# Second normalisation moved into the expert loop, with partial sums scattered and gathered per expert

## The chip, the cores and the metric

The kernel runs on one core of one Trainium2 chip. The metric is the device time of one execution in microseconds, the median of a few runs. TensorE (PE) multiplies matrices, VectorE (DVE) and ScalarE (ACT) work on its outputs, GpSimd (POOL) does small operations and issues the DMAs whose rows are picked by an index list, and SyncE (SP) issues all others.

## What is computed

Two layers of a decoder trunk run over T = 1032 tokens (1024 of a prompt, 8 samples) of width 1024, in float32. A layer is a mixer (windowed attention beside a short convolution), a layer normalisation, a mixture of experts and a second layer normalisation. Cut to the part that matters:

```python
xp = layer_norm(DEEPNORM_ALPHA * xp + mix, ln1_g[l], ln1_b[l])
xp = layer_norm(DEEPNORM_ALPHA * xp + hier_moe(xp, *moe_w), ln2_g[l], ln2_b[l])
# hier_moe: each token goes to exactly two of 32 experts
h = jax.nn.silu(xb @ w_gate[e]) * (xb @ w_up[e])
y = h @ w_down[e]     # times the token's gate, summed over its two experts
```

Each token thus gets two expert outputs, and its second normalisation needs both.

## The kernel before

**Stages of a layer.** The input projection runs over 18 tiles of weight columns; then come attention and output projection tile by tile of 128 tokens, then routing (which tokens go to which expert, worked out with comparisons on VectorE and small matmuls with one-hot matrices), then 32 experts one after the other, then the second normalisation over nine tiles of tokens (eight of 128 rows, one of 8). The first normalisation's output x1 is written to two tensors in DRAM: `xs1`, from which the experts gather, and `ytok`, onto which they add.

**The expert loop.** Experts 0 and 1 come first, with 128 rows of index list each; the other 30 are ordered by their number of tokens, so that experts 14 and 15 again have 128 rows, and the remaining 28 ("narrow") take turns with 96 rows (`MID`) and 64 rows (`HALF`). Index entries without a token point out of bounds, and the DMA skips them. What does not fit would go to a spill branch, which these inputs do not take. For expert e the steps are:
- GpSimd gathers its tokens' rows of x1 (`gather`, L1813), 4 KB each, into one of two buffers.
- TensorE turns them (`gathered`, L840); ScalarE and VectorE copy halves out (`xg_evict`).
- `gate_up` (L857 for the last 32 rows of a 96-row expert, L869 and L871 for narrow ones, L865 for full ones), silu on ScalarE (L1142), product with gate on VectorE (`hidden`, L1598 and L1606).
- `hidden_turned` (L882, L891) and `down` (L912 and L914, L919, or L906), copied to `ys` by ScalarE (L1165) and VectorE (L1621).
- GpSimd's `scatter` (L1830) adds the rows of `ys` onto `ytok` by a DMA that accumulates. It waits for the scatter of the expert before it to land, since both may hit one row.

TensorE's order is gate_up(e), first half of hidden_turned(e), gathered(e+1), second half, down(e). SyncE loads an expert's weights, 2 MB each for gate, up and down, as the buffers (three for gate and up, two for down) come free: the loads for gate and up of e+3 when gate_up(e) is done, that for down of e+2 when down(e) is done.

**After the loop** SyncE waits for both scatter semaphores and reads `ytok` into nine tiles (L501). VectorE makes the statistics of a tile (L1707, L1710), shifts the tile before it (L1714) and finishes it (L1717), with the inverse root of the variance from GpSimd in between (L1907, L1908). SyncE writes each tile to `y_all` (L511); TensorE of the next layer turns it (L540) and begins to project (L551).

`sem` counters carry all dependences: `wait_ge` blocks the engine's own queue in order, so whatever stands behind a waiting instruction waits too. `settle` only marks that a wait has passed.

## Time and profile before

| | us |
|---|---|
| median of 3 runs | 2217.98 |
| lowest and highest | 2217.72, 2220.22 |
| profiled execution | 2221.0 |
| its span | 2219.2 |
| TensorE busy | 2058.5 |
| VectorE busy | 704.0 |
| ScalarE busy | 382.3 |
| GpSimd busy | 298.3 |

The span goes from the first to the last instruction of the profiled execution. TensorE's mean granted clock in it is 0.956 of full speed. A busy time is a sum over stages that have different limits, so each stage is read by itself below. "Landing" is the time from a DMA's issue to the arrival of its last data. In the rows, q0 is the queue of GpSimd's DMAs and q1 that of SyncE's.

### The profile page before, as it was taken

The numbers are of one execution on the slowest core, as the hardware profiler recorded it, in microseconds if no ns is written. First come the engines' busy times: TensorE is split into PE (matmuls) and PEld (weight loads), VectorE is DVE, ScalarE is ACT, GpSimd is POOL, SyncE is SP. The second block draws the span as 40 slices with busy tenths as digits, with TensorE's granted clock in tenths as the row PEclk, the third lists the DMA queues.
The fourth block names the chain that finished last, engine by engine and source line by source line (L and its number), as shares of the span: only waits on it lengthen the run. The fifth ranks groups of instructions, "written<-read, shape, count | busy, mean of one in ns | idle before, by whom it ended". The sixth has DMA issues, their size and how long they took to land.

```text
span 2219.2 us, 31577 instructions
## 1 busy us (share of the span) xinstructions
PE 2058.5 (93%) x12532; PEld 1233.7 (56%) x12532; DVE 704.0 (32%) x1370; ACT 382.3 (17%) x984; POOL 298.3 (13%) x312
## 2 busy tenths in 40 slices
PE   8999999989999999989599999999999989998990
PEld 5666655566555655545366666555765546544550
DVE  4412166671111111111482123767411111111116
ACT  2001123301211111111110111332011111211110
POOL 1200011111111111111331000110011111110104
PEclk9999999999999999989799999999899999998995
DMA  6610013358999999999434110223689999999964
GB/s 226 182 39 29 19 42 116 133 199 317 366 379 383 402 366 382 375 378 345 170 115 115 38 39 11 90 79 130 262 340 367 381 390 380 376 377 372 380 260 158
DMA packets 75368, 527.44 MB, mean 238 GB/s; under 512 B 14554, under 2 KB 23642, under 8 KB 50290
## 3 DMA queue, kind: packets, MB, share of 16 engines
q1 hardware_dynamic: 62162, 491.52, 57.5%
q0 software_dynamic: 13056, 33.84, 6.2%
q8 instruction: 104, 1.70, 0.3%
q14 instruction: 46, 0.38, 0.0%
HBM read 486.21 MB, written 54.60 MB: 244 GB/s over the span
## 4 chain that ended last, share of the span: by engine, by line
PE 88%; DVE 5%; issue 4%; ACT 1%; DMA 1%; POOL 0%; DVEq 0%; SPq 0%; POOLq 0%
PE ps L570 19%; PE ps L869 18%; PE ps L912 10%; PE ps L710 9%; PE ps L865 5%; PE ps L857 5%; PE ps L551 4%; PE ps L840 3%; PE ps L906 2%; PE ps L919 2%; PE ps L891 2%; PE ps L754 1%; PE ps L800 1%; PE ps L657 1%; PE ps L681 1%
## 5 line engine op out<-in xcount | busy, mean ns | idle before, releaser
L570 PE MATMUL ps<-arena 128*128 128x344 f32 x1440 | 421.1, 453 | 0.0
L871 PE MATMUL ps<-arena 128*64 128x256 f32 x1792 | 418.1, 389 | 0.0
L869 PE MATMUL ps<-arena 128*64 128x256 f32 x1792 | 418.0, 389 | 0.0
L570 PEld LDWEIGHTS ps<-arena 128*128 128x128 f32 x1440 | 272.0, 190 | 142.9 <-issue 3.6
L869 PEld LDWEIGHTS ps<-arena 128*64 128x64 f32 x1792 | 237.0, 135 | 164.7 <-issue 23.6
L912 PE MATMUL ps<-arena 128*64 128x512 f32 x448 | 241.4, 689 | 54.7 <-issue 54.6
L914 PE MATMUL ps<-arena 128*64 128x512 f32 x448 | 241.8, 690 | 0.0
L871 PEld LDWEIGHTS ps<-arena 128*64 128x64 f32 x1792 | 236.4, 134 | 0.0
L1830 POOL DMA_INDIRECT ytok<-arena,gidx x64 | 94.0, 1468 | 986.6 <-ACT arena L1165 374.2
L1606 DVE SCALAR_TENSOR_TENSOR arena<-ps,gates,arena 64x256 f32<-64x256 f32 (+1 forms) x128 | 61.1, 477 | 475.2 <-ACT arena L1142 475.2
L710 PE MATMUL ps<-arena 128*128 128x512 f32 x448 | 195.9, 594 | 4.8 <-ACT arena L1090 4.8
L912 PEld LDWEIGHTS ps<-arena 128*64 128x64 f32 x448 | 65.5, 157 | 178.6 <-issue 176.2
L1621 DVE COPY arena<-ps 64x512 f32<-64x512 f32 (+1 forms) x64 | 44.3, 693 | 354.5 <-PE ps L919 204.3
L710 PEld LDWEIGHTS ps<-arena 128*128 128x128 f32 x448 | 84.0, 190 | 107.2 <-issue 107.2
L1142 ACT ACTIVATE arena<-ps 64x256 f32<-64x256 f32 (+1 forms) x128 | 48.8, 381 | 428.5 <-PE ps L871 320.2
L865 PE MATMUL ps<-arena 128*128 128x256 f32 x512 | 117.7, 389 | 1.7 <-ACT arena L1128 1.7
L865 PEld LDWEIGHTS ps<-arena 128*128 128x128 f32 x512 | 95.9, 188 | 24.7 <-issue 3.5
L857 PE MATMUL ps<-arena 128*32 128x256 f32 x1792 | 107.3, 389 | 0.0
L1012 ACT COPY arena<-ps 128x344 f32<-128x344 f32 x90 | 40.0, 444 | 361.3 <-PE ps L570 324.3
L551 PE MATMUL ps<-arena 128*128 128x344 f32 x288 | 88.6, 464 | 5.6 <-ACT arena L1018 5.6
L857 PEld LDWEIGHTS ps<-arena 128*32 128x32 f32 x1792 | 54.5, 108 | 61.6 <-issue 22.8
L1254 DVE SCALAR_TENSOR_TENSOR arena<-arena,sinT 32x344 f32<-32x344 f32 x120 | 75.7, 631 | 28.2 <-ACT arena L1012 16.5
(243 smaller groups left out, 2079.9 us busy)
## 6 DMA issues: line engine op xcount, KB each, us to landing
arena<-in_w_gate SPq DMA_DIRECT2D x64, 2048.0 KB
arena<-in_w_up SPq DMA_DIRECT2D x64, 2048.0 KB
arena<-in_w_down SPq DMA_DIRECT2D x64, 2048.0 KB
arena<-in_w_in SPq DMA_DIRECT2D x36, 512.0 KB, 3.5
arena<-out_y_all SPq DMA_DIRECT2D x16, 512.0 KB, 3.5
xs<-arena SPq DMA_DIRECT2D x16, 512.0 KB, 2.7
ytok<-arena SPq DMA_DIRECT2D x16, 512.0 KB, 3.6
arena<-ytok SPq DMA_DIRECT2D x16, 512.0 KB, 7.5
```

The source lines that it names most:

```text
L551: last = mm(ps[:, c, 0:CH], wring[:, c, k * P:(k + 1) * P], xT[:, k, ch * CH:(ch + 1) * CH], start=(k == 0), stop=(k == KD - 1))
L570: last = mm(ps[:, 3 * half + ch, 0:CH], wring[:, slot, k * P:(k + 1) * P], xT[:, k, ch * CH:(ch + 1) * CH], start=(k == 0), stop=(k == KD ...
L710: last = mm(ps[0:rows, 6 + n, :], mix[:, k, 0:rows], wo[:, k, n * 512:(n + 1) * 512], start=(k == 0), stop=(k == KD - 1))
L840: last = tr(ps[:, k // 4, (k % 4) * P:(k % 4) * P + rows], xg_by_row[slot][0:rows, k], ident[0:rows, 0:rows])
L857: last = mm(ps[QUART * t:QUART * (t + 1), 5, 0:256], xgT[:, slot, k, HALF:MID], w[slot3][q][:, k], start=(k == 0), stop=(k == KD - 1))
L865: last = mm(ps[:, 2 + q, at_c:at_c + 256], xgT[:, slot, k], w[slot3][q][:, k], start=(k == 0), stop=(k == KD - 1))
L869: mm(ps[HALF:P, 2 + q, 0:256], xgT[:, slot, k, 0:HALF], wg_half[slot3][q][:, k], start=(k == 0), stop=(k == KD - 1))
L871: last = mm(ps[0:HALF, 2 + q, 0:256], xgT[:, slot, k, 0:HALF], wu_half[slot3][q][:, k], start=(k == 0), stop=(k == KD - 1))
L912: mm(ps[0:HALF, 6, :], hT[:, f, 0:HALF], wd[slot][:, f, 0:512], start=(f == 0), stop=(f == FD - 1))
L914: last = mm(ps[HALF:P, 7, :], hT[:, f, 0:HALF], wd[slot][:, f, 512:DM], start=(f == 0), stop=(f == FD - 1))
L1254: last = v.scalar_tensor_tensor(rot[to, i % 2], ztmp[of, r % 3, cols], 2.0 * (q % 2) - 1, sinT[of, cols], ALU.mult, ALU.mult)
L1830: g.indirect_dma_start(out=a["ytok"][0], out_offset=bass.IndirectOffsetOnAxis(ap=gidx[0:rows, col:col + 1], axis=0), in_=ys[0:rows, slot], ...
```

## The change

**What is new.** Each token has a first and a second visit: the earlier and the later of its two experts. When expert e is done, `summed(e)` on VectorE adds `ys` to a buffer. For a token's first visit the buffer holds x1, as it was gathered for the expert. For its second visit `part_gather(e)` has overwritten the row by the partial sum from `ytok`. `part_scatter(e)` writes the sums of first visits to `ytok` by a plain scatter, without accumulation. The sums of all rows are normalised at once, and `final_scatter(e)` writes those of second visits to `y_all`. Rows that do not take part have indices out of bounds. `part_gather(e)` waits for `part_scatter(e-1)` to have landed.

**Order on the engines.** VectorE does statistics right after the sum, and `shifted(e-1)` and `normalised2(e-1)` together behind `xg_evict(e+1)`, ahead of `y_evict(e)`. GpSimd has per expert part_gather, final_scatter, gather (now of e+3, into four buffers), part_scatter and the inverse root. The two new lists of indices come from one more pass in the routing: 18 matmuls on TensorE behind gate_up(0) (`visits`), with preparation on VectorE (10 operations) and four small ones after it. The order of experts 0 and 1 is now fixed.

**What goes.** The accumulating scatter, the nine reads of `ytok`, `statistics2` and `normalised2` over nine tiles (L1707 to L1717), their inverse roots (L1907, L1908) and the nine writes of `y_all`. Before layer 1, SyncE reads `y_all` into nine tiles once all final scatters have landed; the first weights of layer 1's projection are loaded ahead of that.

The core of the diff:

```diff
+        xgs = [lnp[:, 0], lnp[:, 1], xg[:, 0], xg[:, 1]]
...
-                sp.wait_ge(s["sc_out0"], 16 * (NE // 2) * (l + 1))
-                sp.wait_ge(s["sc_out1"], 16 * (NE // 2) * (l + 1))
-                settle(sp, s["sp_passed"])
-                for t in range(NT):
-                    sp.dma_start(xin[t][0:tile_rows(t)], a["ytok"][0, t * P:t * P + tile_rows(t), :]
-                                 ).then_inc(s[f"l2_in{t}"], 16)
...
-                    sp.dma_start(a["y_all"][l + 1, t * P:t * P + tile_rows(t), :], xin[t][0:tile_rows(t)]
-                                 ).then_inc(s["x2_out"], 16)
...
+                if l < DEPTH - 1:
+                    for t in range(NT):
+                        sp.dma_start(xin[t][0:tile_rows(t)], a["y_all"][l + 1, t * P:t * P + tile_rows(t), :]
+                                     ).then_inc(s[f"l2_in{t}"], 16)
...
+                def visits():
+                    pe.wait_ge(s["rk_visit"], BASE + l + 1)
+                    for k in range(2):
+                        for t in range(NT):
+                            last = mm(ps[:, 5, 256:256 + 2 * NE], slot_of(k, t),
+                                      block_visit[:, k, t].rearrange("p q n -> p (q n)"),
+                                      start=(k == 0 and t == 0), stop=(k == 1 and t == NT - 1))
+                    last.then_inc(s["rk_visited"], 1)
...
+                    if e == 0:
+                        visits()
...
+                        step.mark(v.scalar_tensor_tensor(visited[:, 1, k], visited[:, 0, k], spilled[:, 0:1],
+                                                         visited[:, 0, 1 - k], ALU.mult, ALU.add))
...
-                    dve.wait_ge(s["ys_free"], BASE + n + 1)
+                    dve.wait_ge(s[f"ln_out{slot}"], 16 * (NE // 2 * l + e // 2))
...
+                def summed(e):
+                    n = NE * l + e
+                    r, x = slice(0, rows_of(e)), xgs[e % NXG]
+                    dve.wait_ge(s["y_a"], BASE + n + 1)
+                    dve.wait_ge(s["y_d"], BASE + n + 1)
+                    if e:
+                        dve.wait_ge(s["part_in"], 16 * ((NE - 1) * l + e))
+                    else:
+                        dve.wait_ge(s["xg_mm"], BASE + n + 3)
+                    v.tensor_tensor(x[r], x[r], ys[r, e % 2], ALU.add).then_inc(s["sum_done"], 1)
+                    dve.wait_ge(s["sum_done"], BASE + n + 1)
+                    for h in range(2):
+                        step.mark(v.bn_stats(stat[r, 6 * h:6 * h + 6], x[r, h * 512:(h + 1) * 512]))
+                    step.wait()
+                    dve.wait_ge(s["l2_rstd"], BASE + n - 1)
+                    v.bn_aggr(mv[r, e % 2], stat[r]).then_inc(s["l2_stat"], 1)
+
+                def shifted(e):
+                    n = NE * l + e
+                    r, x = slice(0, rows_of(e)), xgs[e % NXG]
+                    dve.wait_ge(s["l2_stat"], BASE + n + 1)
+                    v.scalar_tensor_tensor(ys[r, e % 2], x[r], mv[r, e % 2, 0:1], lnp[r, 2], ALU.subtract, ALU.mult
+                                           ).then_inc(s["l2_shift"], 1)
+
+                def normalised2(e):
+                    n = NE * l + e
+                    r = slice(0, rows_of(e))
+                    dve.wait_ge(s["l2_shift"], BASE + n + 1)
+                    dve.wait_ge(s["l2_rstd"], BASE + n + 1)
+                    v.scalar_tensor_tensor(ys[r, e % 2], ys[r, e % 2], rstd[r, e % 2, 0:1], lnp[r, 3], ALU.mult, ALU.add
+                                           ).then_inc(s["l2_done"], 1)
...
+                for e in range(NE):
+                    rows = rows_of(e)
+                    hidden(e, rows, (e // 2 - (0 if e < 2 * EARLY_PAIRS + 2 else 1)) if rows == MID else None)
+                    ht_evict(e, rows)
+                    if e < NE - 1:
+                        xg_evict(e + 1, (e + 1) % 2, rows_of(e + 1))
+                    if e:
+                        shifted(e - 1)
+                        normalised2(e - 1)
+                    else:
+                        visit_rows()
+                    y_evict(e, e % 2, rows)
+                    summed(e)
+                shifted(NE - 1)
+                normalised2(NE - 1)
...
-                    if turn is not None:
-                        pool.wait_ge(s[f"sc_out{slot}"], 16 * (NE // 2 * l + turn))
-                        settle(pool, s["pool_passed"])
-                    pool.sem_inc(s["ys_free"], 1)
-                    pool.wait_ge(s["y_a"], BASE + n + 1)
-                    pool.wait_ge(s["y_d"], BASE + n + 1)
...
-                                         out_offset=bass.IndirectOffsetOnAxis(ap=gidx[0:rows, col:col + 1], axis=0),
-                                         in_=ys[0:rows, slot], in_offset=None, compute_op=ALU.add,
...
+                def part_gather(e):
                     n = NE * l + e
-                    if turn is not None:
-                        pool.wait_ge(s[f"sc_out{slot}"], 16 * (NE // 2 * l + turn))
-                        settle(pool, s["pool_passed"])
-                    pool.sem_inc(s["ys_free"], 1)
-                    pool.wait_ge(s["y_a"], BASE + n + 1)
-                    pool.wait_ge(s["y_d"], BASE + n + 1)
+                    rows = rows_of(e)
+                    pool.wait_ge(s["xg_mm"], BASE + n + 3)
+                    pool.wait_ge(s["part_out"], 16 * n)
                     settle(pool, s["pool_passed"])
-                    if turn_other is not None:
-                        pool.wait_ge(s[f"sc_out{1 - slot}"], 16 * (NE // 2 * l + turn_other))
-                        settle(pool, s["pool_passed"])
+                    g.indirect_dma_start(out=xgs[e % NXG][0:rows], out_offset=None, in_=a["ytok"][0],
+                                         in_offset=bass.IndirectOffsetOnAxis(ap=visit[0:rows, 0, e:e + 1], axis=0),
+                                         bounds_check=T - 1, oob_is_err=False).then_inc(s["part_in"], 16)
+
+                def part_scatter(e):
+                    rows = rows_of(e)
+                    pool.wait_ge(s["sum_done"], BASE + NE * l + e + 1)
+                    settle(pool, s["pool_passed"])
                     g.indirect_dma_start(out=a["ytok"][0],
-                                         out_offset=bass.IndirectOffsetOnAxis(ap=gidx[0:rows, col:col + 1], axis=0),
-                                         in_=ys[0:rows, slot], in_offset=None, compute_op=ALU.add,
-                                         bounds_check=T - 1, oob_is_err=False).then_inc(s[f"sc_out{slot}"], 16)
+                                         out_offset=bass.IndirectOffsetOnAxis(ap=visit[0:rows, 1, e:e + 1], axis=0),
+                                         in_=xgs[e % NXG][0:rows], in_offset=None,
+                                         bounds_check=T - 1, oob_is_err=False).then_inc(s["part_out"], 16)
+
+                def inverse(e):
+                    n = NE * l + e
+                    r = slice(0, rows_of(e))
+                    pool.wait_ge(s["l2_stat"], BASE + n + 1)
+                    settle(pool, s["pool_passed"])
+                    step.link(g.tensor_scalar(rstd[r, e % 2, 1:2], mv[r, e % 2, 1:2], EPS2, None, ALU.add))
+                    g.tensor_tensor(rstd[r, e % 2, 0:1], rstd[r, e % 2, 1:2], mhalf[r], ALU.pow).then_inc(s["l2_rstd"], 1)
+
+                def final_scatter(e):
+                    rows = rows_of(e)
+                    pool.wait_ge(s["l2_done"], BASE + NE * l + e + 1)
+                    settle(pool, s["pool_passed"])
+                    g.indirect_dma_start(out=a["y_all"].rearrange("l t d -> (l t) d"),
+                                         out_offset=bass.IndirectOffsetOnAxis(ap=rki[0:rows, e:e + 1], axis=0),
+                                         in_=ys[0:rows, e % 2], in_offset=None,
+                                         bounds_check=(DEPTH + 1) * T - 1, oob_is_err=False).then_inc(s[f"ln_out{e % 2}"], 16)
...
+                pool.wait_ge(s["rk_visited"], BASE + l + 1)
+                settle(pool, s["pool_passed"])
+                gather(2)
+                gather(3)
+                pool.wait_ge(s["visit_ready"], BASE + l + 1)
+                settle(pool, s["pool_passed"])
+                part_scatter(0)
+                inverse(0)
+                for e in range(1, NE):
+                    part_gather(e)
+                    final_scatter(e - 1)
+                    if e + 3 < NE:
+                        gather(e + 3)
+                    if e < NE - 1:
+                        part_scatter(e)
+                        inverse(e)
+                inverse(NE - 1)
+                final_scatter(NE - 1)
+                part_scatter(NE - 1)
```

**The order on GpSimd.** In the loop's steady part there were two rows per expert (`waits` names the semaphores), a gather at L1813 and an accumulating scatter at L1830:

```order
L1813 DMA arena<-xs,gidx 64x1024 [waits xg_mm]
L1830 DMA ytok<-arena,gidx 1032x1024 [waits sc_out1,y_a,y_d,sc_out0]
L1813 DMA arena<-xs,gidx 96x1024 [waits xg_mm]
L1830 DMA ytok<-arena,gidx 1032x1024 [waits sc_out0,y_a,y_d,sc_out1]
L1813 DMA arena<-xs,gidx 64x1024 [waits xg_mm]
```

After, a 64-row expert has six rows. Lines 1914, 1924, 1932, 1949 are gather, part_gather, part_scatter and final_scatter:

```order
L1924 DMA arena<-ytok,visit 64x1024 [waits xg_mm,part_out]
L1949 DMA out_y_all<-arena,rki 3096x1024 [waits l2_done]
L1914 DMA arena<-xs,gidx 96x1024
L1932 DMA ytok<-arena,visit 1032x1024 [waits sum_done]
L1942 TENSOR_SCALAR rstd<-mv 64x1 [waits l2_stat]
L1943 TENSOR_TENSOR rstd<-rstd,mhalf 64x1 [waits pool_step]
```

Between two scatters to `ytok` there are now a gather from `ytok` that waits for the first (`part_out`), a scatter to the output and the gather of x1.

**The order on VectorE**, a 64-row expert followed by the 96-row one after it, before:

```order
L1606 SCALAR_TENSOR_TENSOR arena<-ps,gates,arena 64x256 [waits ht_mm,silu] x2
L1613 COPY arena<-ps 128x2x64 [waits ht_mm]
L1589 COPY arena<-ps 128x512 [waits gu_mm,xg_mm]
L1621 COPY arena<-ps 64x512 [waits ys_free,dn_mm]
L1598 SCALAR_TENSOR_TENSOR sample_ws<-ps,sample_ws 64x256 [waits ht_mm,silu_q]
L1606 SCALAR_TENSOR_TENSOR arena<-ps,gates,arena 64x256 [waits ht_mm,silu] x2
L1613 COPY arena<-ps 128x2x64 [waits ht_mm]
L1589 COPY arena<-ps 128x4x64 [waits gu_mm,xg_mm]
L1621 COPY arena<-ps 64x512 [waits ys_free,dn_mm]
```

and after:

```order
L1690 SCALAR_TENSOR_TENSOR arena<-ps,gates,arena 64x256 [waits ht_mm,silu] x2
L1697 COPY arena<-ps 128x2x64 [waits ht_mm]
L1672 COPY arena<-ps 128x4x96 [waits gu_mm,xg_mm]
L1728 SCALAR_TENSOR_TENSOR arena<-arena,mv,lnp 96x1024 [waits l2_stat]
L1736 SCALAR_TENSOR_TENSOR arena<-arena,rstd,lnp 96x1024 [waits l2_rstd,l2_shift]
L1705 COPY arena<-ps 64x512 [waits ln_out1,dn_mm]
L1716 TENSOR_TENSOR arena<-arena 64x1024 [waits part_in,y_d,y_a]
L1719 BN_STATS stat<-arena 64x6 [waits sum_done]
L1719 BN_STATS stat<-arena 64x6
L1722 BN_AGGR mv<-stat 64x2 [waits l2_rstd,dve_step]
L1682 SCALAR_TENSOR_TENSOR sample_ws<-ps,sample_ws 64x256 [waits ht_mm,silu_q]
L1690 SCALAR_TENSOR_TENSOR arena<-ps,gates,arena 64x256 [waits ht_mm,silu] x2
```

The sum (L1716) waits for `part_in`, and the statistics and the next expert's `hidden` (L1682, L1690) stand behind it; the two passes (L1728, L1736) stand between the eviction of the next tokens (L1672) and that of the output (L1705).

## Rows read from the trace of the kernel before

**Rows 1.** The page: the span, and two rows of its 40 slices.
```profile
span 2219.2 us, 31577 instructions
...
PE   8999999989999999989599999999999989998990
...
DMA  6610013358999999999434110223689999999964
```

**Rows 2.** Chain of work, layer 1: start us, us, what (two spans of experts).
```profile
1639.00 3.76 PE ps L857 x64
...
1670.19 3.76 PE ps L857 x64
...
1780.72 5.91 issue
...
1840.08 14.71 PE ps L865 x64
...
1887.15 3.77 PE ps L857 x64
```

**Rows 3.** Windows: us, engines' busy (x), PEclk, DMA share, GB/s.
```profile
900.00:1000.00 100.00, 91.69 (x768) 49.48 (x762) 13.78 (x29) 16.68 (x44) 13.35 (x12) 0.91 0.99 378
```

**Rows 4.** DMA, 620 to 1040 us: queue rows; issues, count, median us to landing.
```profile
q1 hardware_dynamic: 10047, 146.33, 87.4%
q0 software_dynamic: 4621, 12.49, 12.0%
...
arena<-in_w_down SPq DMA_DIRECT2D x23, 2048.0 KB
...
ytok<-arena,gidx POOLq DMA_INDIRECT x23, 10.9
arena<-xs,gidx POOLq DMA_INDIRECT x23, 14.3
```

**Rows 5.** Indirect gather issued alone at 499.14 us, weights loading.
```profile
DMA to landing us min/median/max: 11.0/11.0/11.0
```

**Rows 6.** Last scatter of layer 0 at 1076.78 us, nothing else moving.
```profile
DMA to landing us min/median/max: 4.2/4.2/4.2
```

**Rows 7.** DMA queues, 1076 to 1081.2 us: that scatter's packets, MB, share.
```profile
q0 software_dynamic: 80, 0.16, 24.0%
```

**Rows 8.** Waits: who waited for whom, us in total, times, longest.
```profile
POOL ytok L1830 <- DMA ytok<-arena,gidx: 192.7, 20, 11.3
```

**Rows 9.** VectorE's timeline at the end of the program.
```profile
2169.09 0.69 DVE L1621 COPY arena<-ps 64x512 f32<-64x512 f32 x1 [3.30 <-PE ps L914]
2178.46 1.29 DVE L1707 BATCH_NORM_STATS2 stat<-arena 128x6 f32<-128x512 f32 x2 [8.68 <-DMA arena<-ytok]
2179.89 0.21 DVE L1710 BATCH_NORM_AGGREGATE mv<-stat 128x2 f32<-128x12 f32 x1
...
2181.77 1.23 DVE L1714 SCALAR_TENSOR_TENSOR arena<-arena,mv,lnp 128x1024 f32<-128x1024 f32 x1
...
2213.65 1.27 DVE L1717 SCALAR_TENSOR_TENSOR arena<-arena,rstd,lnp 8x1024 f32<-8x1024 f32 x1
```

**Rows 10.** GpSimd's timeline there.
```profile
2170.71 1.42 POOL L1830 DMA_INDIRECT ytok<-arena,gidx  x1 [9.67 <-DVE arena L1621]
...
2182.05 1.03 POOL L1907 TENSOR_SCALAR rstd<-mv 128x1 f32<-128x1 f32 x1 [0.73 <-DVE mv L1710]
2183.26 1.48 POOL L1908 TENSOR_TENSOR rstd<-rstd,mhalf 128x1 f32<-128x1 f32 x1 [0.18 <-POOL rstd L1907]
```

**Rows 11.** TensorE's timeline between the layers.
```profile
1074.52 0.59 PE L914 MATMUL ps<-arena 128*64 128x512 f32 x1
1090.22 1.97 PE L540 MATMUL ps<-ident,arena 128*128 128x128 f32 x8 [15.12 <-DVE arena L1717]
...
1101.42 2.06 PE L551 MATMUL ps<-arena 128*128 128x344 f32 x3 [1.19 <-ACT arena L1018]
```

**Rows 12.** TensorE's timeline, routing of layer 0.
```profile
467.85 3.32 PE L794 MATMUL ps<-arena 128*128 128x64 f32 x28
```

272 lines of the change are left out of this document (152 added, 120 removed).

## The prediction

> **What bounds the kernel now.** I read the slices first. In the two expert stages TensorE and the DMA engines are both at nine tenths or more, and there are two holes, one between the layers and one after the last expert [rows 1]. Then I read the chain of waits through layer 1's experts. A pair of narrow experts (96 and 64 rows) takes 1670.19 - 1639.00 = 31.2 us while TensorE is not held up, which is 15.6 us an expert. Later pairs have stalls of up to 5.9 us before the down projection, put down to "issue" [rows 2]. In such a stretch the DMA engines are busy 0.99 of the time [rows 3], so those stalls are weights that come late. The 28 narrow experts of layer 1 run from 1639.00 to 1840.08 and from 1887.15 to the last output copy at 2169.09 [rows 2, 9]: 201.1 + 281.9 = 483 us, 17.25 us each. I take layer 0 to be the same. From 620 to 1040 us, with the queues full, the weights of 23 experts were asked for [rows 4], so 420 / 23 = 18.3 us is what an expert costs when the DMA engines set the pace.
>
> After the last expert TensorE has no more work: the output copy starts at 2169.09 and the span ends at 2219.2 [rows 1, 9], 50.1 us of scatter, reading back and nine tiles of normalisation. Between the layers TensorE ends at 1075.1 and begins projecting at 1101.42 [rows 11].
>
> **The end of the program: a gain of 35 us.** After the change only the last expert's rows are left. From the rows at the end: output copy 0.69, sum about 1.23 (its nearest row is the pass of the same width), statistics and gap 1.43, aggregate 0.21 and 0.1, the inverse root on GpSimd 1.03 + 1.48 + 0.2 (the shift of 1.23 lies beside it), second pass 1.27 [rows 9, 10]. That is 7.7 us. The final scatter then lands after about 4.2 [rows 6], and the partial scatter behind it on the same queue about 1.5 later; with a last wait of 1 or so the end stands some 15 us after 2169.1. So 50.1 - 15 = 35 us go. Bounds: 30 (a scatter as slow as 9) and 37.
>
> **Between the layers: a gain of 4 us.** The same 7.7 + 4.2 + 0.3 us bring the last scatter to 1087.3. The hidden states are then read back from y_all, nine tiles; today the first statistics of tile 0 start 2178.46 - 2170.71 - 4.2 = 3.5 us after the scatter's landing [rows 6, 9, 10], so the first transposes start at about 1090.8, against 1090.22 now [rows 11]. But three tiles are there at once, where now one comes every 4 us: 3 x 1.97 + 1.2 (the eviction) brings the projections to 1097.9 instead of 1101.42. About 4 us, between 0 and 6. So almost nothing of the normalisation's 36 us on VectorE was exposed here.
>
> **The new index work: 10 us.** TensorE gets 18 matmuls of 64 columns ahead of the first expert's transposes; 14 of them (28 records) took 3.32 us [rows 12], so 18 take 4.3. VectorE's preparation for them, five passes over 576 columns, ends before gate_up(0) of 14.7 us does [rows 2], and costs nothing. Three small steps before rk_done and one matmul add about 1. 5.3 us a layer, 10.6 in all; if the weights are what is waited for later, half of it is absorbed.
>
> **VectorE and GpSimd in the expert loop: covered as work.** VectorE gets 1.23 + 1.43 + 0.3 + 1.23 + 1.27 = 5.5 us an expert [rows 9] beside the 2.4 of 17.25 that it is busy now (13.78 of 100 us [rows 3]). GpSimd, now at 2.3, gets two more DMA issues at 1.42 and the inverse root's 2.5 [rows 10], 5.3 us. As work both fit. What counts is whom VectorE waits for.
>
> **The serial chain per expert: a loss of 143 us.** part_gather(e) waits until part_scatter(e-1) has landed; summed(e) on VectorE waits until part_gather(e) has landed; part_scatter(e) waits for summed(e). Whatever the engines do, no expert can be faster than this ring: sum, landing of a scatter, landing of a gather. Behind the waiting sum on VectorE stands hidden(e+1), for which TensorE's transposes and the down projection wait. Today there is one landing per expert in such a ring: scatter waits for scatter, 20 times visibly and up to 11.3 us [rows 8], and it fits in 17.25. The second landing is the new thing.
>
> Its price is not in the trace in this form. Below: with nothing moving, a scatter with accumulation lands 4.2 us after its issue [rows 6]; two such and a sum, 1.8 + 4.2 + 4.2 = 10.2, would be hidden. Above: among the weight loads a scatter takes 10.9, a gather behind it 14.3 [rows 4], together 1.8 + 25.2 = 27.0. The nearest rows are the scatter's 10.9 and a gather alone among weight loads, 11.0 [rows 5]. Plain writes need no reading of the destination and half of the rows are skipped, so I take 1.9 off the first and 1.0 off the second: 9.0 + 10.0 + 1.8 (sum and four semaphore steps) = 20.8. Skipped rows are not free: the last scatter of 64 rows moved 0.16 MB, 40 rows of 4 KB, in 80 packets, so each skipped row and each completion is a packet too [rows 7]. A weight packet is 146.33 MB / 10047 = 14.6 KB, and a queue-0 packet among them seems to take its turn behind one. That makes the second correction: final_scatter(e-1) and gather(e+3) enter the queue between one part_gather and the next part_scatter, and a gather behind a scatter today costs 14.3 + 1.8 - 10.9 = 5.2 us of the queue [rows 4]. It adds up to 2. The third goes the other way: once the period is above 18.3 the DMA engines idle for part of it, and what falls there is nearer to 4.2: at a period of 20, a twelfth of it idle, and some 2 to 3 us of the ring shorter. Together I take a period of **19.8 us**. 56 x (19.8 - 17.25) = 143 us. The four full experts (23.5 us each) stay as they are.
>
> The Trainium skill ("DMA: Bandwidth & Descriptors", Anatomy of one DMA) prices a GpSimd-issued DMA at 2.0 us plus its bytes at 436 GB/s. By that, some 32 rows of 4 KB would be 2.3 us, the ring under 7, and the loss nothing (the first rival). The trace speaks against it where weights flow: 10.9 and 11.0 [rows 4, 5]. The same page (Queues, rings and completion order) says that an engine changes between queues packet by packet, which is how I read the 14.6 KB above.
>
> **The sum.** 2219.2 + 143 + 10.6 - 35 - 4 = 2333.8 for the span. The median of the runs, 2218.0, lies 1.2 below the profiled span, so **2333 us**. With periods of 18.3 to 21 the same sum gives 2249 to 2401.
>
> **Rivals.**
> The ring is hidden. If both landings are shorter than I take them, below 15.5 us together, the weights go on setting the pace, and only the ends count: 2219.2 - 39 + 10.6 - 1.2 = 2190, and perhaps 5 less, since an accumulation now costs the DMA engines more than a plain row. For it: the 4.2 of rows 6, and that the first twelve narrow experts are not at the DMA limit all the time. Against it: rows 4 and 5. It decides at a ring of 17.25 us. 16%.
> Gain and loss cancel: a period of 17.8, 56 x 0.55 = 31 us, gives 2220. 4%.
> Queue 0 itself is the limit. Four DMAs an expert at up to 5.2 us of queue each, and the hole between the two landings, come to 21.5 or more: 56 x 4.25 = 238, 2219.2 + 238 - 28.4 - 1.2 = 2428. For it: today's two already give 12.0% of all DMA time for 8% of the bytes [rows 4]. Against it: skipped rows carry no data. It decides where the gather of x1, behind two others, delays the next partial scatter by more than 2 us. 12%.
> The change doing nothing of what it says, for instance the spill branch being taken, has no sign in the trace, which shows no instruction of that branch. No chance of its own.
>
> **How the numbers follow.** My forecast 68%, hidden 16%, cancelled 4%, queue limit 12%. The measurement tells 0.2% (4.4 us) from no change. Faster 17%, same 4%, slower 79%. The range 2185 to 2400 takes in half and more of the hidden case; outside stay some 6% below it, 10% of the queue limit's case and 4% of the forecast's own tail.
>
> **What would show it.** The waits: VectorE's sum on the DMA of part_gather, some 2 to 5 us per expert. The partial scatter and gather landing at 8 to 11 us each. Sums following each other by 19 to 20 us. The DMA share in the stages down from 0.99 to about 0.9. TensorE idle before its hidden transposes or the down projection, with its granted clock lower there. The tail from the last down projection to the end about 15 us, the first projection of layer 1 some 22 us after the last of layer 0's experts. If the sum never waits for the DMA, the ring is hidden and I am wrong by 140 us; if the partial scatter's landing grows to 12 or more, the queue is the limit.

## The result, and the profile after

The changed kernel takes 2332.1 us, the median of 4 runs (2322.15 to 2346.55), against 2217.85 us for the kernel before on the same chip. The ratio is 1.0521, with a 95% interval of 1.0462 to 1.0581: slower by 5%. The prediction was 2333 us.

The page of the changed kernel: span and two rows of the 40 slices (tenths busy).

```profile
span 2333.7 us, 32496 instructions
...
PE   8999999999888898787779999999999799978886
...
DMA  6511022378999898898326110213789989889882
```

The last slice, empty on TensorE in the kernel before [rows 1], is filled now, and in both expert stages nines have turned into sevens and eights on TensorE and the DMA engines. One hundred microseconds of layer 0's experts, with the columns of [rows 3]:

```profile
900.00:1000.00 100.00, 85.15 (x688) 45.11 (x687) 38.04 (x57) 15.96 (x41) 24.02 (x30) 0.88 0.91 341
```

Neither resource that was nearly full before is so now: the DMA share went from 0.99 to 0.91 and TensorE's busy time from 91.69 to 85.15 us of 100, with its granted clock going from 0.91 to 0.88. VectorE went from 14 to 38 us of 100, far from its limit. So something waits, and the view of waits says for what (us in total, times, longest):

```profile
DVE arena L1716 <- DMA arena<-ytok,visit: 218.5, 25, 14.0
...
DVE lnp L1716 <- DMA lnp<-ytok,visit: 192.0, 23, 13.7
...
PE ps L938 <- issue: 93.5, 16, 9.8
```

L1716 is the sum; 48 of its 64 instances wait for the gather of partial sums, 8.6 us each. The third line is `hidden_turned` (L938) on TensorE. It needs the hidden states, which VectorE makes behind the waiting sum.

**The ring, step by step.** VectorE's timeline around three narrow experts; in brackets stand the idle time before an instruction and what ended it:

```profile
700.00 1.22 DVE L1716 TENSOR_TENSOR lnp<-lnp,arena 96x1024 f32<-96x1024 f32 x1 [6.18 <-DMA lnp<-ytok,visit]
...
710.38 0.69 DVE L1705 COPY arena<-ps 64x512 f32<-64x512 f32 x1 [1.44 <-PE ps L961]
...
722.00 1.22 DVE L1716 TENSOR_TENSOR lnp<-lnp,arena 64x1024 f32<-64x1024 f32 x1 [10.93 <-DMA lnp<-ytok,visit]
```

GpSimd's timeline there:

```profile
702.12 0.94 POOL L1932 DMA_INDIRECT ytok<-lnp,visit  x1 [9.59 <-DVE lnp L1716]
...
713.10 1.05 POOL L1924 DMA_INDIRECT lnp<-ytok,visit  x1 [8.99 <-issue]
714.46 0.96 POOL L1949 DMA_INDIRECT out_y_all<-arena,rki  x1 [0.30 <-issue]
715.73 0.99 POOL L1914 DMA_INDIRECT lnp<-xs,gidx  x1 [0.31 <-issue]
...
724.11 0.93 POOL L1932 DMA_INDIRECT ytok<-lnp,visit  x1 [7.39 <-DVE lnp L1716]
```

Read them together: sum at 700.00; partial scatter issued 2.1 us later, at 702.12; it lands 10.1 us after its issue, and 0.9 us after that the partial gather goes out, at 713.10; 8.9 us later the next sum can start, at 722.00. That is 22.0 us for one expert. The output it waits to be summed with had been copied at 711.1, so VectorE stood still for 10.93 us. TensorE is held up in its turn: VectorE makes the hidden states from 702.80 on, behind the sum of 700.00 and its statistics, and TensorE's next instruction comes after 4.30 us of idle time:

```profile
703.38 0.42 PE L938 MATMUL ps<-ident,arena 64*128 64x64 f32 x2 [4.30 <-issue]
```

Over all experts whose sum waits in this way, the three parts (sum to issue of the partial scatter, from there to the issue of the partial gather, from there to the next sum) are 2.1 + 9.6 + 10.2 = 21.9 us in layer 0 (22 experts) and 2.1 + 9.7 + 9.1 = 20.9 in layer 1 (26 experts). The landing of the partial scatter is 8.7 us of the second part in both layers; the rest is the step from its landing to the gather's issue. The other experts come sooner, down to 16 us, and the last of a layer 11 us after the one before it.

Where the 114.5 us between the spans of 2219.2 and 2333.7 went, from the starts of the same instructions in both traces:

| stretch | predicted | measured |
|---|---|---|
| 28 narrow experts of layer 0: 483.8 to 564.4 (17.28 to 20.16 each) | +71.5 | +80.5 |
| 28 narrow experts of layer 1: 483.0 to 554.0 (17.25 to 19.79 each) | +71.5 | +71.0 |
| index work: start of layer 0's experts +1.6, first pairs +3.8 and +3.9 | +10.6 | +9.3 |
| the other pairs of full experts | 0 | -1.0 |
| last output copy of layer 0 to the 49th matmul (two records each) of layer 1's projection: 63.6 to 55.2 | -4 | -8.4 |
| mixer of layer 1 | 0 | -1.9 |
| last output copy to the end: 50.1 to 15.0 | -35 | -35.1 |

### The profile page after: what moved, and what is told of

Its sections match the earlier page's. It is cut to its first block, busy times and chain, and to the rows that moved or that the text cites. A ratio compares the mean times of both kernels' runs of the same rounds, so it can differ in the third digit from the quotient of the medians.

```text
span 2333.7 us, 32496 instructions
## 1 busy us (share of the span) xinstructions
PE 2102.4 (90%) x12608; PEld 1248.7 (54%) x12608; DVE 967.1 (41%) x1706; ACT 382.5 (16%) x984; POOL 412.5 (18%) x530
## 4 chain that ended last, share of the span: by engine, by line
PE 86%; issue 8%; DVE 4%; ACT 1%; POOL 1%; DMA 0%; DVEq 0%; SPq 0%; POOLq 0%
PE ps L605 18%; PE ps L916 17%; PE ps L959 11%; PE ps L745 8%; PE ps L912 5%; PE ps L904 5%; PE ps L586 4%; PE ps L887 3%; PE ps L953 2%; PE ps L966 2%; PE ps L938 2%; PE ps L789 1%; PE ps L692 1%; PE ps L716 1%; PE ps L575 1%
## 5 line engine op out<-in xcount | busy, mean ns | idle before, releaser
L605 PE MATMUL ps<-arena 128*128 128x344 f32 x1440 | 421.1, 453 | 0.0
L916 PEld LDWEIGHTS ps<-arena 128*64 128x64 f32 x1792 | 237.1, 135 | 164.7 <-issue 24.4
L959 PE MATMUL ps<-arena 128*64 128x512 f32 x448 | 264.0, 744 | 0.0
L961 PE MATMUL ps<-arena 128*64 128x512 f32 x448 | 263.9, 744 | 0.0
L918 PEld LDWEIGHTS ps<-arena 128*64 128x64 f32 x1792 | 236.3, 134 | 0.1
L959 PEld LDWEIGHTS ps<-arena 128*64 128x64 f32 x448 | 71.0, 171 | 146.6 <-issue 141.4
L938 PE MATMUL ps<-ident,arena 64*128 64x64 f32 (+1 forms) x256 | 56.6, 310 | 95.4 <-issue 93.5
L1716 DVE TENSOR_TENSOR arena<-arena 96x1024 f32<-96x1024 f32 (+2 forms) x32 | 39.1, 1220 | 224.5 <-DMA arena<-ytok,visit 218.5
L1705 DVE COPY arena<-ps 64x512 f32<-64x512 f32 (+1 forms) x64 | 44.3, 693 | 186.5 <-PE ps L966 111.1
L1716 DVE TENSOR_TENSOR lnp<-lnp,arena 96x1024 f32<-96x1024 f32 (+2 forms) x32 | 39.0, 1220 | 198.5 <-DMA lnp<-ytok,visit 192.0
L938 PEld LDWEIGHTS ps<-ident,arena 64*128 64x128 f32 (+1 forms) x256 | 41.0, 206 | 117.6 <-issue 112.2
L1690 DVE SCALAR_TENSOR_TENSOR arena<-ps,gates,arena 64x256 f32<-64x256 f32 (+1 forms) x128 | 57.5, 472 | 104.2 <-ACT arena L1191 103.3
```

The source lines that it names most:

```text
L605: last = mm(ps[:, 3 * half + ch, 0:CH], wring[:, slot, k * P:(k + 1) * P], xT[:, k, ch * CH:(ch + 1) * CH], start=(k == 0), stop=(k == KD ...
L916: mm(ps[HALF:P, 2 + q, 0:256], xgT[:, slot, k, 0:HALF], wg_half[slot3][q][:, k], start=(k == 0), stop=(k == KD - 1))
L918: last = mm(ps[0:HALF, 2 + q, 0:256], xgT[:, slot, k, 0:HALF], wu_half[slot3][q][:, k], start=(k == 0), stop=(k == KD - 1))
L938: last = tr(ps[:, 4 + q, (f % 2) * P:(f % 2) * P + live], hid_by_row[0:live, q, f % 2], ident[0:live, 0:live])
L959: mm(ps[0:HALF, 6, :], hT[:, f, 0:HALF], wd[slot][:, f, 0:512], start=(f == 0), stop=(f == FD - 1))
L961: last = mm(ps[HALF:P, 7, :], hT[:, f, 0:HALF], wd[slot][:, f, 512:DM], start=(f == 0), stop=(f == FD - 1))
```

## The experiments

Ten kernels ran. "Period" below is the mean time of a narrow expert, (last output copy - that of expert 1 - 46.1 for the full pair) / 28. Before it is 17.3 us, after 20.15 in layer 0 and 19.8 in layer 1.

### nochain: the gather no longer depends on the scatter

```diff
-                    pool.wait_ge(s["part_out"], 16 * n)
+                    if l == 0:
+                        pool.wait_ge(s["part_out"], 16 * n)
...
-                    g.indirect_dma_start(out=xgs[e % NXG][0:rows], out_offset=None, in_=a["ytok"][0],
+                    g.indirect_dma_start(out=xgs[e % NXG][0:rows], out_offset=None, in_=a["ytok"][0] if l == 0 else a["xs1"],
...
                     final_scatter(e - 1)
+                    if l == 1:
+                        pool.wait_ge(s["part_out"], 16 * (NE * l + e))
```

> In layer 1 alone the gather of partial sums reads the array of the layer's inputs instead of the array of partial sums, and so waits for no scatter; the wait for the scatter's landing comes after it, ahead of the next gather. It leaves out, in layer 1, the adding of the first expert's part (the second normalisation sees a wrong row); instructions, bytes and passes stay. Theory (the ring scatter, landing, gather, landing, sum sets the period): the sums of layer 1's narrow experts come 17.3 to 18.2 us apart instead of 19.8, the total is 2332 - 28 x 1.6 to 28 x 2.5, 2262 to 2290 us, and layer 0 stays at 20.2 us. Rival (the extra passes, instructions on GpSimd or traffic on queue 0 set the period): within 10 us of 2332.

Measured: 2269.9 us (ratio 1.0227, 1.0203 to 1.0252). Layer 1's period fell to 17.8 us, 55 us in all; layer 0, untouched, had 19.75 in the profiled run, 11 us less in all than in the changed kernel's. That is how far two runs of this loop lie apart: in the five profiled runs that leave layer 0 as it is, its period goes from 19.75 to 20.3. Windows of layer 1, after and then nochain:

```profile
1780.00:2160.00 380.00, 330.49 (x2518) 185.05 (x2518) 142.57 (x215) 57.35 (x147) 91.47 (x113) 0.91 0.91 346
```
```profile
1780.00:2160.00 380.00, 353.77 (x2818) 199.57 (x2811) 160.69 (x240) 61.94 (x160) 99.23 (x124) 0.95 1.00 375
```

The dependence of one landing on the other is what held the experts back: with the same instructions and bytes the DMA engines are full again and the clock is back at 0.95. The sum still waits here, for one landing (5.3 us each, 23 times in layer 1), which is now nearly as long as the weights take.

### novec: almost no second normalisation on VectorE

```diff
-                        step.mark(v.bn_stats(stat[r, 6 * h:6 * h + 6], x[r, h * 512:(h + 1) * 512]))
+                        step.mark(v.bn_stats(stat[r, 6 * h:6 * h + 6], x[r, h * 512:h * 512 + (512 if l == 0 else 8)]))
...
-                    v.scalar_tensor_tensor(ys[r, e % 2], x[r], mv[r, e % 2, 0:1], lnp[r, 2], ALU.subtract, ALU.mult
+                    w = DM if l == 0 else 8
+                    v.scalar_tensor_tensor(ys[r, e % 2, 0:w], x[r, 0:w], mv[r, e % 2, 0:1], lnp[r, 2, 0:w], ALU.subtract, ALU.mult
...
```

(the same width in `normalised2`)

> In layer 1 alone the statistics, the shift and the second pass read and write 8 columns instead of 1024 (it leaves out the second normalisation of nearly all columns in layer 1); the sum, the waits and all transfers stay. Theory (ring): VectorE has 6 us of idle time ahead of each copy of outputs, so the period stays at 19.8 us and the total is within 10 us of 2332, with 2 to 3 us off the tail of the layer. Rival (VectorE's passes delay the next copy of outputs and so everything): layer 1 loses up to 3.5 us for each of 28 experts, about 2235 to 2260 us.

Measured: 2331.4 us (1.0501, 1.0473 to 1.0530), no difference from the changed kernel that the intervals show; layer 1's period is 19.7, and its end is 3 us shorter. VectorE's busy time between 1780 and 2160 us fell from 142.57 to 82.16 us:

```profile
1780.00:2160.00 380.00, 322.89 (x2502) 183.53 (x2498) 82.16 (x208) 56.34 (x145) 89.00 (x111) 0.92 0.90 341
```

The passes that the change is about cost nothing where they stand. The rival falls.

### nofinal: the third transfer without its rows

```diff
-                    rows = rows_of(e)
+                    rows = 2 if l == 1 and e < NE - 2 else rows_of(e)
```

(in `final_scatter`)

> In layer 1 alone the scatter of finished rows carries 2 rows instead of 64 or 96 for experts 0 to 29 (it leaves out nearly all rows of that layer's output); waits and order stay. Theory (the ring is made of two landings, and this transfer stands in front of the scatter of partial sums for part of the time): each landing shorter by 0 to 1 us, layer 1's period 19.8 to 18.0 at most, total 2282 to 2332 us, likeliest 2315. Rival (the bytes on queue 0 set the period): the queue has a third less to move, 2250 us or less.

Measured: 2318.4 us (1.0459, 1.0402 to 1.0517). Layer 1's period was 19.1, with 20.3 in layer 0 of the same run. So this transfer lengthens the ring by some 0.7 us an expert, not much more than the 0.6 by which the unchanged loop differs between runs. In layer 1 the partial scatter's mean landing over all experts went from 8.0 to 7.3 us. In the turns in which the sum waits, though, the gather's part rose from 9.1 to 9.5 us at the same time, and the ring went from 20.9 to 20.5. The rival, that queue 0's bytes set the period, falls.

### thin_weights: the ring without the weight traffic

```diff
+                    k = slice(0, KD if l == 0 else 1)
-                    sp.dma_start(wg[slot], a["w_gate"][l, e].rearrange("(p k) f -> p k f", p=P)
+                    sp.dma_start(wg[slot][:, k], a["w_gate"][l, e].rearrange("(p k) f -> p k f", p=P)[:, k]
```

(the same for `wu`; for `wd` with FD = 4 in place of KD = 8)

> The changed kernel; in layer 1 each load of gate and up weights brings an eighth of its bytes and each load of down weights a quarter (it leaves out most of layer 1's weights, whose places keep older values). Every wait, sum and indirect transfer stays. Theory (the landings of 9 to 10 us come from the weight traffic beside them, as the tail's 3 us with no such traffic say): landings in layer 1 fall to 3 to 4 us, the ring to 8 to 10 us, and the period to what TensorE has to do for one expert, 15.5 to 16.5 us, for a total of 2332 - 28 x 3.3 to 28 x 4.3, 2210 to 2240 us. Rival (an indirect transfer takes 9 us by itself): layer 1 stays at 19.8 us and the total at 2332.

Measured: 2221.5 us (1.0018, 0.9995 to 1.0041), with a period of 15.9 us in layer 1 and 19.9 in layer 0. The view of DMA, 1780 to 2160 us (packets, MB, share; median us from issue to landing):

```profile
q1 hardware_dynamic: 9792, 23.60, 20.2%
q0 software_dynamic: 9154, 15.56, 14.4%
...
ytok<-arena,visit POOLq DMA_INDIRECT x12, 3.2
...
ytok<-lnp,visit POOLq DMA_INDIRECT x10, 3.5
```

The same scatters that in this window take 7.2 and 9.3 us beside the full loads land in 3.2 and 3.5 us here. The sum waits for its DMA 4 times in layer 1 in place of 26. TensorE alone sets the pace:

```profile
1780.00:2160.00 380.00, 379.90 (x3143) 224.90 (x3141) 175.87 (x260) 68.66 (x179) 109.40 (x135) 1.00 0.35 104
```

It is busy for 379.9 of 380 us at the full clock. The loads here are both fewer and in smaller pieces, so this run shows that the landings are made long by the weight loads, not by which property of them.

### after_split2 and after_split4: the same loads in smaller pieces

A DMA of weights reads 16 KB in one piece for each partition. Split in four (`KD // 4`; the waits count 64 in place of 16), or in two with `KD // 2` and 32:

```diff
-                    sp.dma_start(wg[slot], a["w_gate"][l, e].rearrange("(p k) f -> p k f", p=P)
-                                 ).then_inc(s[f"wg_in{slot}"], 16)
...
+                    for dst, w, done in ((wg[slot], "w_gate", f"wg_in{slot}"), (wu[slot], "w_up", f"wu_in{slot}")):
+                        src = a[w][l, e].rearrange("(p k) f -> p k f", p=P)
+                        for i in range(0, KD, KD // 4):
+                            sp.dma_start(dst[:, i:i + KD // 4], src[:, i:i + KD // 4]).then_inc(s[done], 16)
...
```

> Each load of an expert's gate, up or down weights is issued as four DMAs of a quarter of the rows' elements (4 KB in one piece instead of 16 KB); everything else is the changed kernel. Theory (ring with landings of 9 to 10 us because each small transfer takes its turn behind long pieces of the weight loads): landings fall to 5 to 7 us, the ring to 12 to 16 us, below what the weights need for one expert, and the total to 2180 to 2230 us. Rival (landings are long because the DMA engines are 90% busy whatever the size of a piece, or because of the fixed cost of an indirect transfer): landings stay at 9 to 10 us and the total within 15 us of 2332.

> The changed kernel with each weight load issued as two DMAs with pieces of 8 KB. Theory (the landing follows the size of the weight pieces: 9.2 us at 16 KB, 7.3 us at 4 KB in the waits of the ring, so about 7.9 us at 8 KB, if it goes by the size): ring 2.1 + 7.9 + 7.9, 18 us in the waits, total 2215 to 2250 us, between 2332 and 2212. Rival (any split is enough, since it is the number of DMAs in flight and not the size of a piece): 2212 within 6 us.

Measured: after_split4 2212.3 us (0.9971, 0.9959 to 0.9982), after_split2 2233.1 us (1.0064, 1.0042 to 1.0086). The three sizes in the view of DMA, 1780 to 2160 us, first the changed kernel, then with two and with four pieces:

```profile
q1 hardware_dynamic: 8131, 118.54, 80.9%
q0 software_dynamic: 7580, 12.50, 10.0%
...
ytok<-lnp,visit POOLq DMA_INDIRECT x10, 7.2
...
ytok<-arena,visit POOLq DMA_INDIRECT x9, 9.3
```
```profile
q1 hardware_dynamic: 17510, 127.51, 87.4%
q0 software_dynamic: 8101, 13.81, 11.3%
...
ytok<-arena,visit POOLq DMA_INDIRECT x11, 7.5
...
ytok<-lnp,visit POOLq DMA_INDIRECT x10, 7.1
```
```profile
q1 hardware_dynamic: 34926, 127.18, 89.9%
q0 software_dynamic: 8136, 13.74, 11.4%
...
ytok<-lnp,visit POOLq DMA_INDIRECT x10, 6.4
...
ytok<-arena,visit POOLq DMA_INDIRECT x10, 6.6
```

| weight packet (MB / packets) | ring, layer 1: scatter's issue to gather's issue, gather's issue to sum | period, layers 0 and 1 | total |
|---|---|---|---|
| 14.6 KB | 9.7, 9.1 | 20.15, 19.8 | 2332.1 |
| 7.3 KB | 8.4, 8.1 | 18.2, 18.1 | 2233.1 |
| 3.6 KB | 7.6, 7.4 | 17.7, 17.8 | 2212.3 |

The first of the two parts holds about 1 us between the scatter's landing and the gather's issue; the scatter's landing alone is 8.7, 7.4 and 6.5 us. The weight queue moves more per microsecond in the lower rows than in the first, and still the small transfers beside it land sooner. So it is how the loads are cut that shortens the landings, and not how busy the engines are.

The rows also say where the time goes. Share times 380 us times 16 engines, over packets, is the mean time of a packet: 0.60, 0.30 and 0.16 us for the weights, but 0.080, 0.085 and 0.085 us for queue 0. The small transfers' own packets are no faster; it is the time between them that shrinks. The Trainium skill ("DMA: Bandwidth & Descriptors", Queues, rings and completion order) says that an engine changes between queues packet by packet. The trace fits that, with 9.4, 8.2 and 7.5 us (mean of the two parts) for the three sizes of packet, though it doesn't show the order of the packets on an engine.

What stays open is size against number: a split halves the pieces and doubles the DMAs, so that these runs cannot tell the size of a piece from the number of DMAs in flight. My rival, that any split is enough, gave 2212 for two pieces and falls, but only in that form.

The scatter's landing of 6.5 us with four pieces lies within the 5 to 7 that I expected and the total in its range, but the ring does not: it takes 16.8 and 17.1 us in the two layers where the sum waits (30 times, 4.2 us each), not 12 to 16, and so stands only just below the period of 17.7. With two pieces I had expected parts of 7.9 us and 2215 to 2250; the ring takes 18.6 us in 53 turns and still sets the pace. The changed kernel with four pieces is faster than both kernels that this study began with, than the one before by 0.3%.

### before_split4: the same split without the ring

The edit of after_split4, in the kernel before.

> The kernel before, with each weight load issued as four DMAs with pieces of 4 KB, as after_split4 has them. Theory (in after_split4 the smaller pieces helped by shortening the landings in the ring; the kernel before has no landing on its path, its DMA engines are busy all the time): within 12 us of 2218, 2206 to 2230 us. Rival (smaller pieces speed up the weight loads themselves, whatever waits for a landing): about 2218 - 120, 2100 us.

Measured: 2232.0 us (1.0061, 1.0045 to 1.0078), so slower than before, and 2 us above the range that I gave. The period went from 17.3 to 17.5. The smaller pieces bring no gain of their own; they cost 13 us, and after_split4 won 120 us in spite of that, so its gain comes through the ring. The landings do fall here too. The scatter's median between 1780 and 2160 us, before and then with four pieces, at a DMA share of 0.96 and 1.02:

```profile
ytok<-arena,gidx POOLq DMA_INDIRECT x21, 10.6
```
```profile
ytok<-arena,gidx POOLq DMA_INDIRECT x21, 8.2
```

A landing shorter by 2.4 us is worth nothing where the path doesn't wait for it. Why the smaller pieces cost 0.2 us an expert was not looked into.

### lagged: the ring cut

The residual is added for first visits only, by a factor per row (`opens`), so the partial scatter takes its rows right after the output copy. The partial gather goes out behind it and is waited for one expert later:

```diff
+                    v.scalar_tensor_tensor(ys[r, e % 2], x[r], opens[r, e:e + 1], ys[r, e % 2],
+                                           ALU.mult, ALU.add).then_inc(s["sum_done"], 1)
...
                     if e:
-                        shifted(e - 1)
-                        normalised2(e - 1)
+                        summed(e - 1)
...
                     y_evict(e, e % 2, rows)
-                    summed(e)
+                    if e < NE - 1:
+                        opened(e)
+                    else:
+                        summed(e)
+                    if e:
+                        shifted(e - 1)
+                        normalised2(e - 1)
...
                 for e in range(1, NE - 1):
+                    inverse(e - 1)
                     part_gather(e)
+                    part_scatter(e)
                     final_scatter(e - 1)
...
```

> The same sums and passes, with the ring cut: the scatter of partial sums takes the rows as soon as the outputs are copied (the residual is added there, for the rows that open a token, by a per-row factor of 1 or 0), so it no longer waits for the gather of partial sums; the gather is issued right after it and is waited for one expert later, where the full sum, the statistics, the shift and the second pass stand. All three transfers and one pass of VectorE more (1.3 us) remain. It holds for inputs in which no token overflows its expert, as here; the branch for overflow is not adapted. Theory (ring): the period falls to what the weights and TensorE ask, 17.3 to 18 us, in both layers: 2332 - 56 x 2 to 56 x 2.7, plus 2 to 5 us of tail, 2185 to 2225 us. Rival (queue 0's traffic or VectorE's work sets the period): 2310 us or more.

Measured: 2295.9 us (1.0352, 1.0328 to 1.0375), a period of 19.0 in both layers. That is a miss: 36 us of the expected 107 to 147 came. VectorE's timeline shows a new wait:

```profile
884.91 0.69 DVE L1707 COPY arena<-ps 64x512 f32<-64x512 f32 x1 [4.18 <-DMA out_y_all<-arena,rki]
...
904.64 0.69 DVE L1707 COPY arena<-ps 64x512 f32<-64x512 f32 x1 [1.23 <-DMA out_y_all<-arena,rki]
```

and GpSimd's the issue that belongs to the second:

```profile
892.04 0.93 POOL L1975 DMA_INDIRECT out_y_all<-arena,rki  x1 [0.30 <-issue]
```

The output copy at 884.91 is followed by the sum, and then the issues of partial gather, partial scatter and, at 892.04, final scatter. This lands at 904.6, 12.6 us after it was issued, third in a row of four. It carries the rows of the expert before the one copied at 884.91, and its landing frees their buffer in `ys` for the copy at 904.64. So I had cut one ring and made another: 7.1 us of steps and one landing of 12.6, 19.7 us. The copy of outputs on VectorE and ScalarE was held up by this DMA, where the sum had been before. A second such ring stands just below it, through the partial gather. This was issued at 889.18, 4.3 us after the copy, the full sum waited for it until 900.63, and with the sum and its statistics VectorE was ready for the next copy at 903.4, 18.5 us after the last one. Over the whole run the sum still waits 40 times for this gather, 4.1 us each.

### lagged_split2 and lagged_split4

Both edits together.

> lagged with each weight load issued as four DMAs with pieces of 4 KB. In lagged the copy of outputs waits for the landing (11.7 us) of the scatter of finished rows two experts back, which is now issued late; with landings at about 7 us nothing should wait for a landing. Theory (landing times are what holds lagged at 18.9 us per expert): 2190 to 2215 us, the DMA engines busy all the time. Rival (queue 0's work or VectorE's holds lagged): 2270 us or more.

> lagged with each weight load issued as two DMAs with pieces of 8 KB. Theory: the path that holds lagged (copy of outputs, sum, issue of the scatter of finished rows, its landing) has one landing of 11.7 us at 16 KB and about 7 us of other steps; at 8 KB the landing is about 9.5 us and the path 17 us, just under what the weights ask, so 2205 to 2225 us, with half of the 13 us that pieces of 4 KB cost the kernel before. Rival (a piece of 8 KB is no help here): 2270 us or more.

Measured: lagged_split4 2219.4 us (1.0006, 0.9996 to 1.0016), lagged_split2 2211.4 us (0.9965, 0.9953 to 0.9976). The periods are 17.7 and 17.8, and 17.6 and 17.7. The longest line of waits on the final scatter fell from 314.5 us (25 times) in lagged to this in lagged_split2:

```profile
ACT arena L1216 <- DMA out_y_all<-arena,rki: 183.4, 22, 9.8
```

and the windows show the DMA engines full again:

```profile
1780.00:2160.00 380.00, 346.19 (x2726) 194.36 (x2724) 179.95 (x250) 59.98 (x154) 100.32 (x121) 0.94 1.00 375
```

lagged_split4 came out 4 us above its range, lagged_split2 in the middle of its. With one landing in the ring in place of two, pieces of 8 KB are small enough to fill the DMA engines, although ScalarE's copy still waits for the final scatter 22 times, 8.3 us each. lagged_split2 and after_split4 cannot be told apart (0.9965 and 0.9971, with intervals that overlap); both beat the kernel before by 0.3%.

Three ways to shorten the ring thus end at the same period, 17.6 to 17.8 us, at a DMA share of 1.00 to 1.02. Of the 2.7 us an expert that the changed kernel lost, 2.3 (129 us over 56 experts) are then the ring, and some 0.4 (22 us) stay when it no longer sets the pace. I put the 0.4 down to the larger traffic on queue 0, but the rows show less than that. Between 1780 and 2160 us, the kernel before and then nochain:

```profile
q1 hardware_dynamic: 8786, 127.82, 84.5%
q0 software_dynamic: 4006, 10.35, 11.0%
```
```profile
q1 hardware_dynamic: 8799, 128.09, 88.4%
q0 software_dynamic: 8413, 14.06, 11.0%
```

Queue 0 moves 36% more in twice as many packets, and takes no more of the engines' time: its packets of 4 KB take 0.18 us on average in nochain, but 0.26 in the kernel before, whose scatters accumulate. It is the weight packets that take longer, 88.4% for almost the same bytes in place of 84.5%, and why is not shown. In the runs with a split the 0.4 also holds the cost of the smaller pieces, 0.2 in before_split4. So it is an upper bound for the traffic, and its cause stays open.

## Why the prediction was right, point by point

**The bound and its shift.** "No expert can be faster than this ring" was the step that decided, and it held: nochain's layer 1 gives 55 us back when one dependence is removed, novec's nothing when most of VectorE's new work is. Of the signs named in advance, the landings (8.7 us for the partial scatter, 9.1 to 10.2 from the gather's issue to the sum), the experts' distance (20.0 on average), the DMA share (0.91), TensorE's idle time ahead of the hidden states and the tail (15.0) came as written. The sum's wait was longer than written and the first projection came sooner, at 20.4 us in place of 22. It is these signs and the two runs that bear the prediction out, more than the time: the range that I gave, 2185 to 2400, was wide enough to take in 2190, where nothing is lost to the ring at all.

**The ring's price.** Predicted were 1.8 + 9.0 + 10.0 = 20.8 us while weights flow; measured 2.1 + 9.6 + 10.2 and 2.1 + 9.7 + 9.1. The mean of all narrow experts is 19.97, against the 19.8 taken. That this came so close is in part luck. The two corrections that led from 20.8 to 19.8 were guesses: "2 to 3 us shorter" does not follow from a twelfth of the time being idle, which is less than 2 us of a ring of 20.8 even if the landings cost nothing there. Nor is it a steady 19.8, but single experts take between some 16 and 26 us, the last few of a layer aside. Where the sum waits, the ring is above my 20.8 in both layers, and the experts whose sum doesn't wait pull the mean down. The term came to 151.5 us in place of 143. The nearest rows [rows 4, 5], from a loaded stretch, were the right ones to take, and the idle row [rows 6] the wrong one: thin_weights shows that it would have been right without the weight loads, with 3.2 to 3.5 us. For the same reason the rule of the Trainium skill ("DMA: Bandwidth & Descriptors", Anatomy of one DMA), an estimate of 2.3 us for such a transfer, is about 1 us below what this kernel shows at a DMA share of 0.35, and far below the 8.7 us that it shows at 0.91.

**How long the sum waits.** I wrote 2 to 5 us per expert; it was 8.6. What was wrong was to take the wait as little more than the excess of the ring over the old period (20.8 - 17.25 = 3.6). In the timeline above the output copy comes 10.4 us after the sum before it, and the rest of the ring is wait. The total doesn't depend on that.

**Queue 0.** The correction of up to 2 us for the transfers between the two landings: nofinal shows 0.7 for one of the two, hardly clear of the 0.6 between runs. The rival in which that queue is the limit is refuted by nochain, which has all of queue 0's bytes and a period of 17.8, and by thin_weights, with 15.9. Its sign, a partial scatter of 12 us or more, did not come either: the longest landing in the changed kernel is 11.4. Part of what spoke for it is gone as well: the 12.0% of the DMA time for 8% of the bytes became 10.0% for 9.5% between 1780 and 2160 us.

**The end.** 15.0 us from the last output copy to the end against 15 predicted. The parts were not as close as the sum. The final scatter goes out after 8.0 us (7.7 predicted), and the last landing comes 3.9 us after that, at 2330.5 (5.7 predicted). The program then ends 3.1 us later, where I had 1, of which one DRAIN instruction on GpSimd takes 2.6. The last two DMAs:

```profile
2326.63 0.99 POOL L1949 DMA_INDIRECT out_y_all<-arena,rki  x1 [2.28 <-DVE arena L1736]
2327.93 0.91 POOL L1932 DMA_INDIRECT ytok<-arena,visit  x1 [0.30 <-issue]
```

**Between the layers.** Here a size was off. From the last output copy to the first matmul of the projection, which is what I had costed, it was -5.8 us in place of -4, just within my bound of 6. But another 2.5 us went in the projection's first block, for which I had no term, -8.4 in all. TensorE's timeline after, to be held against [rows 11]:

```profile
1176.02 4.23 PE L575 MATMUL ps<-ident,arena 128*128 128x128 f32 x24 [15.01 <-DMA arena<-out_y_all]
1181.49 4.87 PE L586 MATMUL ps<-arena 128*128 128x344 f32 x16 [1.24 <-ACT arena L1067]
```

The transposes start 15.0 us after the last matmul (I had 15.7), against 15.1 before. But I had costed three tiles at 3 x 1.97, the duration of a row that ran at half clock. They took 4.23 us, since the clock rose during them, and the first projection block took 4.87 us where that of the kernel before took 7.39. The windows of the granted clock (third number from the end), after and then before:

```profile
1176.00:1180.50 4.50, 4.23 (x24) 3.79 (x24) 0.00 (x0) 2.09 (x3) 0.00 (x0) 0.68 1.02 409
1181.00:1187.00 6.00, 5.51 (x24) 3.91 (x25) 0.13 (x1) 0.79 (x2) 0.08 (x1) 1.00 0.58 229
```
```profile
1101.00:1105.00 4.00, 3.58 (x7) 2.19 (x8) 3.82 (x6) 0.28 (x1) 2.51 (x2) 0.50 0.35 143
```

Before, the three blocks of transposes had 2.05 us of idle time between them and the projection began at 1.2 GHz. After, they run back to back and it begins at 2.4 GHz. The term lacked this. It is read from both traces alone; no run changes the distance of the transposes and nothing else.

**The index work.** 18 matmuls took 4.12 us (4.3 predicted), and all of it came to 9.3 in place of 10.6. They stand behind gate_up(0), not ahead of the first expert's transposes as the prediction has it.

The errors were +8.5 in the experts and -8.7 in the rest (-4.4 between the layers, -1.3 in the index work, -1.0 in the full pairs, -1.9 in the mixer, -0.1 at the end). So 2333 against 2332.1 is luck: it hides two misses of more than 8 us each.

## What to carry to other kernels

When work that needed one DMA landing per turn of a loop gets a second one that depends on the first, add up the landings as they are beside the loop's other traffic, and not as they are alone: here 3.2 to 3.5 us became 9 to 10. If the sum is above the turn's length, look at the dependence and at the pieces of the competing transfers first, and at the arithmetic last: here cutting the dependence in one layer gave 55 us, smaller pieces 120, and taking away most of the arithmetic of one layer nothing. When you cut such a ring, look at once for the next one through a buffer's release, as in lagged.

## What the runs showed of the hardware that was not expected

The landing of a small indirect transfer falls when the loads beside it are cut into smaller packets, even as the DMA share rises: the partial scatter in the ring of layer 1 landed in 8.7, 7.4 and 6.5 us at weight packets of 14.6, 7.3 and 3.6 KB and DMA shares of 0.91, 0.99 and 1.02. In the kernel before, the scatter's median went from 10.6 to 8.2 us with four pieces. A split by four of the loads costs 0.6% where no landing sets the pace (before_split4), and the same split wins 5.1% where a ring of landings sets the pace.

TensorE's granted clock, 0.95 in the expert stages of the kernel before, was 1.00 between 1780 and 2160 us of thin_weights, where TensorE had no idle time. There a narrow expert takes 15.9 us, against 17.3 in the kernel before with its full weights. So about 1.4 us an expert is what the weights cost that kernel, an estimate, since the two kernels differ in more than the weights.
